# Expert weight slices as two 1 MB transfers each, gate and up read in runs of 2 KB, and a gather that reads contiguous token columns

## Chip, cores and metric

The kernel runs on one core of one Trainium2 chip. The metric is the device time of one execution in microseconds (us), lower is better. The median of three runs of the kernel before is 1991.88 us (1989.06 to 1994.02).

## What is computed

One inference step of a two-layer decoder (`DEPTH = 2`, `D_MODEL = 1024`) in float32, for 256 prompt tokens and 32 sample tokens, 288 rows in all. Each layer has a recurrent mixer, a cross-attention into 256 memory tokens and a mixture of experts, each followed by a layer norm. The change touches only the experts. There are 4 groups of 8 experts, and a token goes to 2 of the 32:

```python
def hier_moe(x, w_grp, b_grp, w_er, b_er, w_gate, w_up, w_down):
    xt = x.reshape(bsz * T, D)
    ...                                   # router: top-1 of 4 groups, top-2 of 8 experts
    for gi in range(N_GROUPS):
        hid = (jax.nn.silu(jnp.einsum('nd,edf->nef', xt, w_gate[gi]))
               * jnp.einsum('nd,edf->nef', xt, w_up[gi]))
        out = out + jnp.einsum('nef,efd->nd', hid * combine[:, gi, :, None], w_down[gi])
```

`w_gate` and `w_up` are 1024 x 512 per expert, `w_down` is 512 x 1024: 2 MB each, 96 matrices and 201 MB a layer, all of which are read.

## The kernel before

The program is written engine by engine in raw order: each engine has its own queue of instructions, and semaphores join them. SyncE (SP) issues nearly all transfers, in program order.

Experts are worked off in quads of 4. For each quad up to 32 tokens per expert are gathered: `gather(it)` multiplies X (tokens on the partitions) by a one-hot matrix `PG`, so that `XG` holds the 4 x 32 picked tokens with the model dimension on the partitions, in 8 slices (k = 0..7) of 128.
The weights of a quad come in 12 chunks of 2 MB (2,097,152 bytes): 4 of gate, 4 of up, 4 of down, each with a slice of all four experts. For gate and up a chunk holds 256 rows of the model dimension, which is two slices of 128. Before, a partition takes two neighbouring rows of each expert (4 KB in one run, `(j f)`), so slice j holds every second row, and `x_cols` takes every second column of X to match. For down a chunk holds 128 rows, 4 KB each, of the four experts.

Chunks land in a ring of 8 slots (`RING`), 6 of which are the slots of `W` and 2 are in `scr`. The first 8 chunks of a layer (gate and up of its first quad) are loaded ahead, at the end of the attention. After that SP waits for `chunk_done` of chunk c, which TensorE counts up after the last product with it, and issues chunk c + 8 into the same slot. TensorE waits for `chunk_in` of the slot before it uses a chunk (`experts`).

TensorE's order for a quad is: 4 gate chunks, the gather of the next quad, 4 up chunks, 3 scatter products, the transposes of the hidden rows, the other scatter products, the transposes of `PW`, and 4 down chunks. One round of this over 8 quads does for a layer with these inputs. Ahead of the first quad stand the router and `gather(0)`; after the last quad come the last scatter, the layer norm and, in layer 0, the input projections of layer 1, whose six first weight units (`W<-in_w_in_c`, 2 MB each in runs of 2 KB) SP issues right behind the last chunk of layer 0.

Of the kernel before, what the change touches and what calls it, by code (L numbers as in the profile page):

```python
# [10 lines left out]
P = 128  # L11
# [20 lines left out]
def build(nc, I, O):  # L32

    _, SEQ, D = I["x_prompt"].shape
    DB, DS, _ = I["x_sample"].shape
    NA, _, HEADS, DK, HDV = I["state_hgrn"].shape
    NC_, GDV = I["state_gla"].shape[0], I["state_gla"].shape[4]
    DEPTH, _, MEM, MH, MHD = I["cache_mem_k"].shape
    GROUPS, EPG, _, DE = I["w_gate"].shape[1:]
# [6 lines left out]
    ROWS = [P] * PT_ + [NS]  # L46
# [5 lines left out]
    QUAD = P // CAP  # L52
    QUADS = NE // QUAD
    RING = 8
    KK = 4
    CHUNKS = 3 * KK
# [14 lines left out]
    with ctx:  # L71
        sems = {}

        def S(name):
            if name not in sems:
                sems[name] = ctx.enter_context(nc.semaphore(name))
            return sems[name]

        def sb(name, shape, dt=F32):
            return ctx.enter_context(nc.sbuf_tensor(name, shape, dt))  # L80
# [13 lines left out]
        X = sb("X", [P, TT, D])  # L94
# [39 lines left out]
        for l in range(2):  # L134
            r, nv = Region(), DVC[l] * P
            m = dict(q=r.take(HEADS, NT), k=r.take(HEADS, NT), b=r.take(HEADS, NT),
                     g=r.take(HEADS * DVC[l], NT), v=r.take(TT, HEADS * nv),
                     qkd=r.take(2 * NT), kexp_all=r.take(DB * P),
                     o=r.take(KC, NT), ktok=r.take(TT, P), sq=r.take(DVC[l], NT), rs=r.take(NT),
                     s1=r.take(nv), sf=r.take(nv), dec=[r.take(DB + PT_), small[:, :, :].rearrange("p a b -> p (a b)")[:, 0:DB + PT_]],  # L140
                     s0=r.take(DB, nv))
# [73 lines left out]
        def ring_slot(l, c):  # L215

            s = c % RING
            return (END[l] - SLOTS + s) % SLOTS if s < SLOTS else s

        def chunk(l, c):  # L220

            s = ring_slot(l, c)
            return W[:, s, :] if s < SLOTS else EXTRA[:, s - SLOTS, :]
# [68 lines left out]
        def count_at(name, l, n):  # L292
# [2 lines left out]

        LNS = 3 * DEPTH
        mem_src = I["mem_prompt"][0].rearrange("(i p) d -> p i d", p=P)
        expert_rows = [I["w_gate"].rearrange("l g (h e) (k p j) f -> (l g h) k p e (j f)", e=QUAD, p=P, j=2),
                       I["w_up"].rearrange("l g (h e) (k p j) f -> (l g h) k p e (j f)", e=QUAD, p=P, j=2),
                       I["w_down"].rearrange("l g (h e) (k p) d -> (l g h) k p e d", e=QUAD, p=P)]  # L300

        block = ctx.enter_context(nc.Block())

# [4 lines left out]
        def _(sp):  # L308
# [14 lines left out]
            n = 0  # L323
            rm1 = None
            for l in range(DEPTH):
# [34 lines left out]
                def load_chunk(c, quad):  # L360

                    m, k = c % CHUNKS // KK, c % KK
                    dst = chunk(l, c).rearrange("p (e n) -> p e n", e=QUAD)
                    sp.dma_start(dst, expert_rows[m][quad][k]).then_inc(S(f"chunk_in{c % RING}_{l}"), 16)  # L364

                caches = [I[name][l, b].rearrange("(i p) h d -> p i (h d)", p=P) for name in ("cache_mem_k", "cache_mem_v") for b in range(DB)]
                for i in range(2 * DB):
# [14 lines left out]
                for c, n in enumerate(range(end - SLOTS, end)):  # L382
                    used(n)
                    load_chunk(c, l * QUADS)
                    if n + 1 == UNIT[l, "mo0"]:

                        sp.wait_ge(S("memv_out"), 16 * (l + 1))
                        sp.wait_ge(S("oa_ready"), count_at("oa_ready", l, TT))
                        for x in range(SLOTS, RING):
                            load_chunk(x, l * QUADS)  # L390
# [4 lines left out]
                with sp.Fori(0, rm1 * (QUADS // 2) + (QUADS // 2 - 1)) as ii:  # L395
                    for c in range(2 * CHUNKS):
                        sp.wait_ge(S(f"chunk_done{l}"), ii * (2 * CHUNKS) + (c + 1))
                        load_chunk(c + RING, (ii * 2 + (c + RING) // CHUNKS) % QUADS + l * QUADS)
# [133 lines left out]
        def _(pe):  # L532
# [256 lines left out]
            def moe(l):  # L789
# [32 lines left out]

                def x_cols(t, k):

                    return X[0:ROWS[t], t, k // 2 * (2 * P):(k // 2 + 1) * (2 * P)].rearrange("t (p j) -> t p j", j=2)[:, :, k % 2]

                def gather(it):

                    pe.wait_ge(S(f"pg_part{l}"), it * TT + TT)
                    for k in range(KC):  # L830
                        for t in range(TT):
                            last = mm(ps[:, k // 4, (k % 4) * P:(k % 4 + 1) * P], x_cols(t, k),  # L832
                                      PG[0:ROWS[t], t, :, :].rearrange("p j c -> p (j c)"), start=(t == 0), stop=(t == TT - 1))
                        if k == 3:
                            last.then_inc(S(f"xg_ps0{l}"), 1)
                    last.then_inc(S(f"xg_ps1{l}"), 1)

                gather(0)
                def experts(c, it2, banks, x):

                    pe.wait_ge(S(f"chunk_in{c % RING}_{l}"), it2 * (2 * CHUNKS // RING * 16) + (c // RING + 1) * 16)
                    w = chunk(l, c).rearrange("p (e a n) -> p e a n", e=QUAD, n=HALF)
                    k0 = c % KK * (2 // len(banks))
                    for a in range(2):
                        bank = banks[a % len(banks)]
                        k = k0 + (a if len(banks) == 1 else 0)
                        for j in range(QUAD):
                            last = mm(ps[j * CAP:(j + 1) * CAP, bank, :], x[:, k, j * CAP:(j + 1) * CAP], w[:, j, a, :],  # L849
                                      start=(k == 0), stop=(k == x.shape[1] - 1))  # L850
                    last.then_inc(S(f"chunk_done{l}"), 1)
# [3 lines left out]
                with pe.Fori(0, rm1 + 1) as rd:  # L855
                    with pe.Fori(0, QUADS // 2) as pp:
                        for odd in range(2):
                            it = rd * QUADS + (pp * 2 + odd)
                            it2, c0 = rd * (QUADS // 2) + pp, odd * CHUNKS
                            pe.wait_ge(S(f"xg_a{l}"), it + 1)  # L860
                            pe.wait_ge(S(f"xg_d{l}"), it + 1)
                            pe.wait_ge(S(f"ht{l}"), it + 1)
                            for c in range(KK):
                                experts(c0 + c, it2, [2], XG)
                            gather(it + 1)
                            pe.wait_ge(S(f"h_ready{l}"), it + 1)
                            for c in range(KK, 2 * KK):
                                experts(c0 + c, it2, [3], XG)
                            pe.wait_ge(S(f"y_sb{l}"), it + 1)
                            pe.wait_ge(S(f"pwt_sb{l}"), it + 1)  # L870
                            scatter(it, range(0, 3))

                            pe.wait_ge(S(f"h_ready{l}"), it + 2)
                            for f in range(DE // P):
                                last = tr(ps[:, 2, f * P:(f + 1) * P], HS[:, f * P:(f + 1) * P], ident)
                            last.then_inc(S(f"ht_ps{l}"), 1)
                            scatter(it, range(3, SCATTERS))

                            pe.wait_ge(S(f"acc{l}"), it * SCATTERS + SCATTERS)
                            pe.wait_ge(S(f"pw_part{l}"), it * TT + TT)  # L880
                            for t in range(TT):
                                last = tr(ps[:, 6, cols(t)], PW[0:ROWS[t], t, :, :].rearrange("p j c -> p (j c)"), ident[0:ROWS[t], 0:ROWS[t]])
                            last.then_inc(S(f"pwt_ps{l}"), 1)
                            pe.wait_ge(S(f"ht{l}"), it + 2)
                            for c in range(2 * KK, CHUNKS):
                                experts(c0 + c, it2, [4, 5], HT)
# [608 lines left out]
```

## Time and profile before

| | |
|---|---|
| median of 3 runs | 1991.88 us (1989.06 to 1994.02) |
| profiled execution, its own time | 1992.93 us |
| its span (first to last instruction) | 1991.2 us |
| TensorE busy | 1569.8 us (79%) |
| VectorE / ScalarE / GpSimd busy | 463.3 / 288.1 / 112.2 us |
| moved by DMA | 535.09 MB, mean 269 GB/s |
| mean granted TensorE clock | 0.856 of full speed |

Matmuls are pipelined, so a busy TensorE is not a TensorE at its peak. The mean DMA rate is over stages that differ much: the two stages of experts take about 45% of the span and move three quarters of the bytes.

### The profile page before, as it was taken

The numbers are of one execution on the slowest core, as the hardware profiler recorded it, in microseconds if no ns is written. First come the engines' busy times: TensorE is split into PE (matmuls) and PEld (weight loads), VectorE is DVE, ScalarE is ACT, GpSimd is POOL, SyncE is SP. The second block draws the span as 40 slices with busy tenths as digits, with TensorE's granted clock in tenths as the row PEclk, the third lists the DMA queues.
The fourth block names the chain that finished last, engine by engine and source line by source line (L and its number), as shares of the span: only waits on it lengthen the run. The fifth ranks groups of instructions, "written<-read, shape, count | busy, mean of one in ns | idle before, by whom it ended". The sixth has DMA issues, their size and how long they took to land.

```text
span 1991.2 us, 20594 instructions
## 1 busy us (share of the span) xinstructions
PE 1569.8 (79%) x8446; PEld 839.8 (42%) x8446; DVE 463.3 (23%) x993; ACT 288.1 (14%) x522; POOL 112.2 (6%) x234
## 2 busy tenths in 40 slices
PE   8997899786977676777599878997869776767763
PEld 6766447535322221222275664475453222212221
DVE  0347401333111001111410664004231110111104
ACT  1233102301000000000122321123010000000000
POOL 3122100000000000000010221000000000000000
PEclk9986899885988888888799668998858888888886
DMA  9431434581999999999924223335918999999993
GB/s 336 150 125 46 142 106 157 182 340 62 360 409 410 410 410 410 410 410 410 347 85 136 89 80 116 144 118 199 358 65 329 409 410 409 410 409 410 410 410 128
DMA packets 167244, 535.09 MB, mean 269 GB/s; under 512 B 5582, under 2 KB 23054, under 8 KB 167184
## 3 DMA queue, kind: packets, MB, share of 16 engines
q1 hardware_dynamic: 162752, 519.98, 67.6%
q0 software_dynamic: 2704, 7.98, 1.3%
q10 hardware_dynamic: 1728, 6.29, 0.9%
q8 instruction: 42, 0.69, 0.1%
q14 instruction: 18, 0.15, 0.0%
HBM read 521.75 MB, written 12.49 MB: 268 GB/s over the span
## 4 chain that ended last, share of the span: by engine, by line
PE 50%; DMA 25%; SPq 13%; DVE 8%; ACT 2%; issue 2%; DVEq 0%; ACTq 0%; POOL 0%
SPq L364 12%; PE ps L557 11%; DMA W<-in_w_gate 9%; DMA scr<-in_w_gate 8%; PE ps L603 6%; PE ps L849 6%; PE ps L832 6%; PE ps L592 6%; DMA scr<-in_w_down 2%; DMA scr<-in_w_up 2%; PE ps L685 2%; PE ps L572 2%; DVE scr L1226 2%; PE ps L704 1%; DMA W<-in_w_up 1%
## 5 line engine op out<-in xcount | busy, mean ns | idle before, releaser
L849 PE MATMUL ps<-W,scr 128*32 128x512 f32 x2304 | 335.6, 729 | 130.9 <-DMA W<-in_w_gate 85.7
L557 PE MATMUL ps<-XT,W 128*128 128x288 f32 x896 | 225.1, 415 | 3.0 <-ACT XT L953 2.8
L849 PEld LDWEIGHTS ps<-W,scr 128*32 128x32 f32 x2304 | 75.3, 125 | 357.1 <-issue 181.0
L557 PEld LDWEIGHTS ps<-XT,W 128*128 128x128 f32 x896 | 173.5, 194 | 53.3 <-ACT XT L953 4.1
L1436 DVE TENSOR_TENSOR scr<-scr,ps 128x512 f32<-128x512 f32 x16 | 11.0, 688 | 744.0 <-PE ps L849 744.0
L832 PE MATMUL ps<-scr,X 128*128 128x128 f32 (+1 forms) x864 | 173.7, 335 | 9.1 <-DVE scr L1404 9.1
L849 PE MATMUL ps<-scr 128*32 128x512 f32 x768 | 117.3, 741 | 77.0 <-DMA scr<-in_w_gate 34.5
L832 PEld LDWEIGHTS ps<-scr,X 128*128 128x128 f32 (+1 forms) x864 | 134.3, 211 | 65.2 <-issue 27.1
L592 PE MATMUL ps<-W,scr 128*128 128x512 f32 x256 | 110.3, 593 | 1.6 <-ACT scr L981 1.6
L849 PEld LDWEIGHTS ps<-scr 128*32 128x32 f32 x768 | 23.9, 120 | 155.0 <-DMA scr<-in_w_gate 51.0
L815 PE MATMUL ps<-scr 128*128 128x512 f32 x144 | 82.4, 689 | 2.4 <-ACT scr L1117 2.2
L592 PEld LDWEIGHTS ps<-W,scr 128*128 128x128 f32 x256 | 48.5, 190 | 62.2 <-issue 60.3
L603 PE MATMUL ps<-W,scr 128*128 128x512 f32 x128 | 61.0, 638 | 9.6 <-DVE scr L1254 9.6
L1295 DVE COPY scr<-ps 128x512 f32<-128x512 f32 x36 | 24.9, 692 | 169.8 <-PE ps L704 169.2
L1414 DVE TENSOR_TENSOR scr<-scr,ps 128x512 f32<-128x512 f32 x72 | 49.5, 687 | 56.9 <-PE ps L815 56.9
L603 PE MATMUL ps<-W,XT 128*128 128x512 f32 x128 | 61.5, 642 | 1.5 <-ACT XT L1088 1.5
L1109 ACT ACT_TABLE_LOAD x16 | 20.5, 1283 | 283.7 <-PE ps L849 283.7
L1101 ACT ACTIVATE scr<-ps 128x512 f32<-128x512 f32 x18 | 10.8, 597 | 332.5 <-PE ps L849 292.7
L815 PEld LDWEIGHTS ps<-scr 128*128 128x128 f32 x144 | 27.8, 226 | 58.5 <-issue 38.0
L476 POOL TENSOR_TENSOR GB<-scr 128x128 f32<-128x128 f32 (+1 forms) x28 | 13.4, 477 | 652.4 <-DVE scr L1194 627.8
L550 PE MATMUL ps<-masks,X 128*128 128x128 f32 (+1 forms) x144 | 23.6, 316 | 27.9 <-DVE X L1289 16.0
L603 PEld LDWEIGHTS ps<-W,scr 128*128 128x128 f32 x128 | 25.9, 205 | 43.8 <-issue 32.6
(286 smaller groups left out, 1514.2 us busy)
## 6 DMA issues: line engine op xcount, KB each, us to landing
W<-in_w_gate SPq DMA_DIRECT2D x48, 2048.0 KB, 23.7
W<-in_w_up SPq DMA_DIRECT2D x48, 2048.0 KB, 23.9
W<-in_w_down SPq DMA_DIRECT2D x48, 2048.0 KB, 23.9
scr<-in_w_up SPq DMA_DIRECT2D x16, 2048.0 KB, 23.9
scr<-in_w_gate SPq DMA_DIRECT2D x16, 2048.0 KB, 23.5
scr<-in_w_down SPq DMA_DIRECT2D x16, 2048.0 KB, 23.9
scr<-in_cache_mem_k SPq DMA_DIRECT2D x16, 1024.0 KB, 7.4
scr<-in_cache_mem_v SPq DMA_DIRECT2D x16, 1024.0 KB, 6.6
```

Source lines behind the costliest of these rows:

```text
L364: sp.dma_start(dst, expert_rows[m][quad][k]).then_inc(S(f"chunk_in{c % RING}_{l}"), 16)
L557: last = mm(bank[:, 0:NT], w[:, k, c * P:(c + 1) * P], XT[:, k, :], start=(k == 0), stop=(k == KC - 1))
L572: last = mm(bank[:, :], XT[:, k, cols(c)], w[:, k, :], start=(k == 0), stop=(k == KC - 1))
L592: last = mm(bank, memT[:, k, c * P:(c + 1) * P], w[:, k, :], start=(k == 0), stop=(k == KC - 1))
L603: last = mm(ps[:, 2 * t + j, :], src[:, k, cols(t)], w[j][:, k, :], start=(k == 0), stop=(k == KC - 1))
L685: last = mm(ps[:, b // per, (b % per) * nv:(b % per + 1) * nv], m["kexp"][:, b, :], m["v"][0:NS, 2, h * nv:(h + 1) * nv], start=True, stop ...
L815: last = mm(ps[:, 7 - n % 2, :], PWT[:, cols(t)], Y[:, j * HALF:(j + 1) * HALF], start=True, stop=True)
L832: last = mm(ps[:, k // 4, (k % 4) * P:(k % 4 + 1) * P], x_cols(t, k), PG[0:ROWS[t], t, :, :].rearrange("p j c -> p (j c)"), start=(t == 0) ...
L849: last = mm(ps[j * CAP:(j + 1) * CAP, bank, :], x[:, k, j * CAP:(j + 1) * CAP], w[:, j, a, :], start=(k == 0), stop=(k == x.shape[1] - 1))
L1226: tell(red(m["st"][0:R, t, 0:C], ms.rearrange("p l t -> p t l"), AX.X, ALU.add), S("st_ready"))
L1295: tell(cp(dst[:, 2 * j:2 * j + 2, :].rearrange("p c m -> p (c m)"), ps[:, j, :]), S("kt_d"))
L1414: ins = tt(a, a, ps[:, bank, :], ALU.add)
```

## The change

Every chunk becomes two transfers of 1 MB. For gate and up, transfer j brings rows 128 j to 128 j + 127 of the 256, so that a partition takes one row of 2 KB of each of the four experts, and the two halves land interleaved in the slot in the layout as before. For down, transfer j brings two of the four experts, in runs of 4 KB as before. The semaphore of a chunk counts 32 instead of 16. The gather reads 128 neighbouring columns of X for slice k.

```diff
-        expert_rows = [I["w_gate"].rearrange("l g (h e) (k p j) f -> (l g h) k p e (j f)", e=QUAD, p=P, j=2),
-                       I["w_up"].rearrange("l g (h e) (k p j) f -> (l g h) k p e (j f)", e=QUAD, p=P, j=2),
-                       I["w_down"].rearrange("l g (h e) (k p) d -> (l g h) k p e d", e=QUAD, p=P)]
+        expert_rows = [I["w_gate"].rearrange("l g (h e) (k j p) f -> (l g h) k j p e f", e=QUAD, p=P, j=2),
+                       I["w_up"].rearrange("l g (h e) (k j p) f -> (l g h) k j p e f", e=QUAD, p=P, j=2),
+                       I["w_down"].rearrange("l g (h j e) (k p) d -> (l g h) k j p e d", j=2, e=QUAD // 2, p=P)]
...
                     m, k = c % CHUNKS // KK, c % KK
-                    dst = chunk(l, c).rearrange("p (e n) -> p e n", e=QUAD)
-                    sp.dma_start(dst, expert_rows[m][quad][k]).then_inc(S(f"chunk_in{c % RING}_{l}"), 16)
+                    for j in range(2):
+                        dst = chunk(l, c).rearrange("p (e j n) -> p j e n", e=QUAD, j=2)[:, j]
+                        if m == 2:
+                            dst = chunk(l, c).rearrange("p (j e n) -> p j e n", j=2, e=QUAD // 2)[:, j]
+                        sp.dma_start(dst, expert_rows[m][quad][k][j]).then_inc(S(f"chunk_in{c % RING}_{l}"), 16)
...
                 def x_cols(t, k):

-                    return X[0:ROWS[t], t, k // 2 * (2 * P):(k // 2 + 1) * (2 * P)].rearrange("t (p j) -> t p j", j=2)[:, :, k % 2]
+                    return X[0:ROWS[t], t, k * P:(k + 1) * P]
...
-                    pe.wait_ge(S(f"chunk_in{c % RING}_{l}"), it2 * (2 * CHUNKS // RING * 16) + (c // RING + 1) * 16)
+                    pe.wait_ge(S(f"chunk_in{c % RING}_{l}"), it2 * (2 * CHUNKS // RING * 32) + (c // RING + 1) * 32)
```

On SP's queue, this is the order before at the end of the attention of layer 0 and the start of the experts' loop (the loads ahead, then the loop's first chunk; ISA and REGISTER_ALU rows are arithmetic on the quad's address and on the count that is waited for):

```order
-L364 DMA W<-in_w_gate 128x4x1024 x4
-L364 DMA scr<-in_w_up 128x4x1024 x2
-L364 DMA W<-in_w_up 128x4x1024 x2
-L392 TENSOR_LOAD rounds
-L392 ISA x2
-L395 UNCONDITIONAL_BRANCH
-L395 ISA
-L364 ISA
-L364 DMA W<-in_w_down 128x4x1024
-L397 REGISTER_ALU
```

And this is the same place of the changed kernel, where the numbers of the lines are higher by 3:

```order
+L367 DMA W<-in_w_gate 128x4x512 x8
+L367 DMA scr<-in_w_up 128x4x512 x4
+L367 DMA W<-in_w_up 128x4x512 x4
+L395 TENSOR_LOAD rounds
+L395 ISA x2
+L398 UNCONDITIONAL_BRANCH
+L398 ISA
+L367 ISA
+L367 DMA W<-in_w_down 128x2x1024
+L367 ISA
+L367 DMA W<-in_w_down 128x2x1024
+L400 REGISTER_ALU
```

Each chunk has two issues, back to back, in place of one; no chunk has changed its place. On TensorE's queue no instruction has moved or been added.

## Rows read from the trace of the kernel before

**Rows 1.** The page, part 2: DMA share and rate in 40 slices.

```profile
DMA  9431434581999999999924223335918999999993
GB/s 336 150 125 46 142 106 157 182 340 62 360 409 410 410 410 410 410 410 410 347 85 136 89 80 116 144 118 199 358 65 329 409 410 409 410 409 410 410 410 128
```

**Rows 2.** Windows of the experts' stages: stretch, busy times, clock, DMA share, GB/s.

```profile
core 0: us, PE busy (x) PEld busy (x) DVE busy (x) ACT busy (x) POOL busy (x), PEclk, DMA share, GB/s
520.00:560.00 40.00, 35.65 (x239) 14.58 (x235) 6.91 (x16) 4.51 (x6) 0.00 (x0) 0.91 1.02 409
650.00:700.00 50.00, 35.96 (x212) 13.62 (x204) 5.07 (x9) 4.10 (x5) 0.00 (x0) 0.87 1.03 410
...
1520.00:1560.00 40.00, 35.96 (x247) 14.88 (x243) 6.91 (x16) 4.51 (x6) 0.00 (x0) 0.91 1.03 409
...
1900.00:1930.00 30.00, 22.43 (x144) 9.66 (x136) 0.00 (x0) 1.88 (x2) 0.00 (x0) 0.90 1.02 409
```

**Rows 3.** The chain that ended last, layer 0: start us, us, what.

```profile
482.10 15.06 PE ps L832 x48
...
498.14 9.44 PE ps L849 x64
```

**Rows 4.** The same chain at the end of layer 0's experts.

```profile
932.12 24.43 DMA scr<-in_w_down
...
956.60 3.39 PE ps L849 x16
...
987.18 23.02 PE ps L557 x86
```

**Rows 5.** The page, part 6: issues, KB each, median us to landing.

```profile
W<-in_w_gate SPq DMA_DIRECT2D x48, 2048.0 KB, 23.7
...
scr<-in_w_gate SPq DMA_DIRECT2D x16, 2048.0 KB, 23.5
```

**Rows 6.** SP's queue in order of time: start us, us, issues.

```profile
502.06 6.09 SPq L364 DMA_DIRECT2D W<-in_w_down  x4
```

**Rows 7.** Line L364 (chunk issues): duration ns min/median/max, first and last start.

```profile
L364 SPq DMA_DIRECT2D W<-in_w_gate x48: 372/4692/10370, 401.6 to 1875.8; - x48
L364 SPq DMA_DIRECT2D W<-in_w_down x48: 372/4718/10378, 502.1 to 1916.8; - x48
```

**Rows 8.** SP's waits: us in total, times, longest us.

```profile
SPq L364 <- PE ps L849: 246.9, 87, 20.5
```

**Rows 9.** Windows of transfers alone: stretch, clock, DMA share, GB/s.

```profile
10.00:18.00 8.00, 1.00 1.04 387
...
404.00:406.00 2.00, 1.00 1.03 422
...
940.00:950.00 10.00, 0.83 1.03 411
...
960.00:970.00 10.00, 0.98 1.04 387
970.00:980.00 10.00, 0.53 1.04 387
261.00:265.00 4.00, 1.00 1.04 399
245.00:247.00 2.00, 1.00 1.05 406
```

**Rows 10.** Windows inside gathers (line L832): PE, PEld busy (count touching the window), clock.

```profile
482.48:482.90 0.42, 0.42 (x4) 0.42 (x3) 0.50 0.00 0
...
508.60:509.07 0.47, 0.47 (x5) 0.47 (x4) 1.00 1.00 410
509.07:509.27 0.20, 0.20 (x3) 0.08 (x1) 1.00 1.07 430
```

**Rows 11.** Windows inside line L772, attention products with contiguous operands.

```profile
378.37:379.86 1.49, 1.49 (x9) 1.49 (x8) 0.50 0.00 0
395.62:396.29 0.67, 0.67 (x8) 0.67 (x7) 1.00 0.99 410
```

**Rows 12.** The gather's and L772's windows as wholes.

```profile
482.10:497.20 15.10, 15.05 (x48) 11.40 (x48) 0.50 0.00 0
507.60:516.40 8.80, 8.76 (x48) 6.75 (x48) 1.00 1.03 411
...
395.40:399.24 3.84, 3.83 (x32) 3.65 (x32) 1.00 0.35 140
```

## Prediction

> **What bounds the kernel now.** I read the page's slices first. In slices 11 to 18 (counted from 0) and again in 31 to 38 the DMA engines are full and move 409 to 410 GB/s; nowhere else does that last [rows 1]. These are the two stages of experts. The windows there show what the page's shares hide: DMA share 1.02 to 1.03 (transfers overlap a little), while TensorE is busy 36 us of 50 [rows 2]. So in these stages the weights set the time, and TensorE has slack.
>
> The chain that ended last gives the borders of such a stage. In layer 0 it is held by TensorE and VectorE until the gather of the first quad, L832, 482.10 to 497.16 us, then by the first chunks [rows 3]. SP issues the first chunk of the stream at 502.06 [rows 6], when chunk 0 has been used. The last chunk lands at 932.12 + 24.43 = 956.55 [rows 4]. A layer has 96 chunks (64 gate issues, so 192 chunks over both layers) [rows 5]; 8 are loaded ahead, 88 are in the stream. 88 x 2.097 MB at 410 GB/s are 88 x 5.115 = 450.1 us, against 454.5 us from issue to landing. The stage's length is bytes over rate, plus 4.4 us for the first and last transfer. What precedes the first issue, and what follows the last landing, adds to it one to one.
>
> **Part 1: runs of 2 KB for gate and up.** Of the 88 chunks in a layer's stream 28 are gate, 28 up and 32 down. Down keeps its 4 KB runs. The question is what 56 chunks per layer cost in 2 KB runs. The trace has a long stream of such runs on the same queue, right behind the last chunks: the units of w_in_c. From 940 to 950 us (4 KB) the rate is 411 GB/s, from 960 to 980 (2 KB) it is 387, with the DMA share at 1.04; the first units of the kernel, also 2 KB, give 387 again [rows 9]. Full engines, fewer bytes: so it is the run that costs, not a gap. A chunk takes 2.097/0.387 = 5.419 us in place of 5.115, 0.304 us more; 2 x 56 x 0.304 = **+34.0 us**.
>
> From both sides: shorter bursts of 2 KB runs reach 399 to 406 GB/s, but a 4 KB transfer alone reaches 422 as well [rows 9]. Like for like, 406 against 422 is 0.196 us a chunk, 22 us in all; the most favourable reading, 406 against the 410 of the stream, is 0.050 us, 6 us in all. The other end is 387 against 411, 0.317 us, 36 us. I take 387 against 410, since those are the rows with many transfers in flight, as in this stream. The bursts have rows 4 KB apart in memory, w_in_c over 12 KB; the new slices lie back to back, which is why the lower end stays in the range.
>
> The Trainium skill speaks against this price: "DMA: Bandwidth & Descriptors", section Specifications, puts the run needed for line rate at 512 B, so that 2 KB would cost nothing and the sum would be 0. The same page, "Why small descriptors are slow", has some 3 beats of overhead a packet; as an estimate that is 67 beats per 64, against 131 per 128 for 4 KB, 2.3%, or 13 us over the 112 chunks. The rows above show 5.9% between the rates.
>
> **Part 2: two transfers per chunk.** SP issues 176 more transfers in the two streams. The shortest issue takes 0.37 us, the median 4.7 us [rows 7], which is the pace of the engines: SP stands in the issue until the queue has room. Two issues of 0.37 fit in 5.1 us seven times, and they are covered by that back-pressure; with the cover gone they would cost 176 x 0.37 = 65 us. Behind the issue stand only further chunks and, at the end, the w_in_c units. Queue depth: a chunk lands 23.7 us after its issue [rows 5], so 4 to 5 transfers are in flight. If the limit is a number of transfers, halves leave about 12 us in the queue. SP waits for `chunk_done` up to 20.5 us [rows 8], longer than that; but SP waits there only when all 8 slots are issued and unused. With a shorter queue the other slots are still to be issued while TensorE is busy elsewhere, and the engines run dry only when 8 chunks (41 us) have landed unused, before as after. So 0. From above: if all of the 4.4 us left over in a stream were a price per transfer (0.05 us), doubling the number would add 4.4 us a layer, 8.8 us.
>
> The chunks ahead (8 x 0.3 = 2.4 us later) are hidden: slices 9 and 29 show DMA at 62 and 65 GB/s [rows 1] before the first is used at 498.14 [rows 3].
>
> **Part 3: the gather.** Only `gather(0)` of each layer is on the path, 15.06 us [rows 3]; the other gathers lie in TensorE's slack. At first sight a contiguous X pays there: a gather at clock 1.00 takes 8.76 us for 48 products, 183 ns each, while L772, with contiguous operands of the same shape, takes 3.83 us for 32, 120 ns [rows 12]. At that ratio gather(0) would drop by 15.05 x (1 - 120/183) = 5.2 us, 10.4 us over both layers. But closer windows say where the 183 comes from. Each window of [rows 10, 11] runs from the start of one load to the start of another, and its count takes in a load that is still under way at its beginning. At full clock, four strided loads start in the 0.47 us within the 128-row tiles, 117 ns each, against 0.67/6 = 112 ns for contiguous ones. The time goes at the change from 128 rows to 32 (and back): 0.20 us in which the loader is busy for 0.08. At clock 0.50 (1.2 GHz), at which gather(0) runs, two strided loads start in 0.42 us, 210 ns each, and seven contiguous ones in 1.49 us, 213 ns each: no difference. The row changes stay. I take 0, and 10.4 us as the far end.
>
> **Sum.** 34.0 + 0 + 0 = +34 us on the profiled execution's 1992.9 us (span 1991.2 and 1.7 around it): 2027 us. It stands 1.05 us above the median, so the median forecast is 1991.9 + 34 = **2026 us**.
>
> **The rivals.**
> *The 2 KB run costs nothing (ends on the other side: not slower).* Place: the 112 chunks. For it: 399 to 406 in bursts, and slices that are contiguous in memory, unlike w_in_c's rows. Against it: 387 in both long streams and full engines in each. It gives 1991.9 us; it decides from 405.7 GB/s on (0.054 us a chunk, 6 us, the 0.3% that measurement of this kernel can tell from no change). By the skill's 512 B this is what would happen. Chance 0.05.
> *A mild price,* as in the bursts like for like: +13 to +22 us, 2005 to 2014 us. Chance 0.10.
> *The strided load is what makes the gather slow.* Then 34 - 10.4 = +24, 2016 us. For it: 183 against 120 ns. Against it: the closer windows. Chance 0.06. With the free run as well it is 1981 us, the only way that I see to faster; 0.02.
> *Halves cost more:* 34 + 8.8 = +43, 2035 us, or worse if the queue runs dry in TensorE's pauses. Chance 0.09.
> *As forecast,* +28 to +38: 0.68.
>
> **Range and chances.** 2008 to 2037 us holds the forecast, the strided case, most of the mild and of the costlier case, about 0.85. Slower by over 0.3% (6 us): 0.92; within 0.3%: 0.05; faster: 0.03.
>
> **What would show it.** Right: the experts' windows at a DMA share of 1.03 to 1.04 with about 387 GB/s in gate and up and 410 in down, mean near 395; the stream's start unmoved near 502 us and its end at about 974 us; issues of some 2.5 us; gather(0) at 14 to 15 us. Wrong: windows at 405 or more; a DMA share under 1.00, which would mean a dry queue; gather(0) near 10 us.

## The result and the profile after

The changed kernel takes 2020.48 us (median of 4 runs, 2015.84 to 2021.68), against 1991.76 us before: 28.7 us or 1.4% slower, ratio 1.014 with a 95% interval of 1.012 to 1.0161. A second set of runs gave 2021.45 against 1992.62 us, ratio 1.0147 (1.0131 to 1.0163). The forecast was 2026 us, in a range of 2008 to 2037.

The page of the changed kernel, part 2, answers to [rows 1]:

```profile
DMA  9432335491999999999923324244909999999993
GB/s 342 153 108 64 122 109 190 161 355 33 396 396 396 392 391 396 396 396 390 377 84 129 108 85 131 104 170 166 361 36 385 396 396 391 392 396 396 395 390 153
```

The engines are as full as before, and the plateaus are at 390 to 396 GB/s where they were at 409 to 410. Windows of the changed kernel (columns as in [rows 2]) show the two kinds of runs apart:

```profile
410.00:420.00 10.00, 9.82 (x16) 4.24 (x17) 0.00 (x0) 1.61 (x3) 3.83 (x3) 0.69 1.05 387
...
600.00:650.00 50.00, 37.73 (x231) 13.59 (x223) 6.90 (x16) 3.49 (x5) 0.00 (x0) 0.83 1.04 396
650.00:700.00 50.00, 33.64 (x194) 11.89 (x195) 0.76 (x2) 3.50 (x4) 0.00 (x0) 0.80 1.04 390
...
950.00:960.00 10.00, 9.90 (x66) 2.73 (x59) 2.56 (x4) 0.60 (x1) 0.00 (x0) 0.89 1.03 411
```

The chunks loaded ahead, all gate and up (410 to 420 us), move at 387, the last down chunks (950 to 960) at 411, and a stretch with both lies between. TensorE has slack as before, so the rate sets the length. Its chain at the two ends of layer 0's stage:

```profile
480.46 15.06 PE ps L835 x48
...
496.50 9.58 PE ps L852 x64
506.08 8.44 PE ps L835 x48
```

```profile
952.62 19.06 DMA scr<-in_w_down
...
971.72 1.97 PE ps L852 x16
```

And SP's queue at the start of the two streams of the changed kernel:

```profile
500.41 6.80 SPq L367 DMA_DIRECT2D W<-in_w_down  x8
```

```profile
1510.29 7.04 SPq L367 DMA_DIRECT2D W<-in_w_down  x8
```

The first gather takes 15.06 us, as before. The first issue comes at 500.41 us and the last landing at 952.62 + 19.06 = 971.68: a stream of 471.3 us against 454.5, +16.8 [rows 4, 6]. With the same marks the whole execution divides into five stretches. (Layer 1 before: first issue 1501.51, last landing 1955.88; changed: 1510.29 and 1981.36. The third column is the second profile of the same changed kernel.)

| stretch, us | before | changed | changed again |
|---|---|---|---|
| start to first issue, layer 0 | 502.1 | 500.4 | 503.0 |
| stream of layer 0 | 454.5 | 471.3 | 471.3 |
| to first issue, layer 1 | 545.0 | 538.6 | 541.9 |
| stream of layer 1 | 454.4 | 471.1 | 471.1 |
| to the end | 35.3 | 32.7 | 32.8 |
| span | 1991.2 | 2014.1 | 2020.1 |

The streams cost 16.8 and 16.7 us, 33.5 in all, in both profiles. The rest is 10.6 us shorter in the first and 4.7 us in the second. The first profile is the fastest execution of its set (2015.84 us), the second (2021.82 us) lies near the median, and 33.5 - 4.7 is the distance of the medians.

### The profile page after: what moved, and what is told of

Its sections match the earlier page's. It is cut to its first block, busy times and chain, and to the rows that moved or that the text cites. A ratio compares the mean times of both kernels' runs of the same rounds, so it can differ in the third digit from the quotient of the medians.

```text
span 2014.1 us, 21026 instructions
## 1 busy us (share of the span) xinstructions
PE 1596.6 (79%) x8446; PEld 852.9 (42%) x8446; DVE 462.2 (23%) x993; ACT 288.0 (14%) x522; POOL 112.3 (6%) x234
## 4 chain that ended last, share of the span: by engine, by line
PE 48%; SPq 27%; DMA 11%; DVE 8%; ACT 3%; issue 3%; DVEq 0%; ACTq 0%; POOL 0%
SPq L367 27%; PE ps L560 11%; PE ps L606 6%; PE ps L595 5%; PE ps L835 5%; PE ps L852 5%; DMA scr<-in_w_gate 3%; DMA W<-in_w_gate 3%; PE ps L575 2%; DMA scr<-in_w_down 2%; PE ps L688 2%; PE ps L707 1%; DVE scr L1229 1%; PE ps L775 1%; DVE scr L1228 1%
## 5 line engine op out<-in xcount | busy, mean ns | idle before, releaser
L852 PE MATMUL ps<-W,scr 128*32 128x512 f32 x2304 | 343.1, 742 | 139.1 <-DMA W<-in_w_gate 92.1
L835 PE MATMUL ps<-scr,X 128*128 128x128 f32 (+1 forms) x864 | 199.7, 373 | 9.2 <-DVE scr L1407 9.2
L835 PEld LDWEIGHTS ps<-scr,X 128*128 128x128 f32 (+1 forms) x864 | 151.9, 239 | 75.1 <-issue 45.9
L818 PE MATMUL ps<-scr 128*128 128x512 f32 x144 | 76.0, 638 | 3.5 <-ACT scr L1120 2.3
L606 PEld LDWEIGHTS ps<-W,scr 128*128 128x128 f32 x128 | 25.8, 205 | 43.7 <-issue 32.5
## 6 DMA issues: line engine op xcount, KB each, us to landing
W<-in_w_gate SPq DMA_DIRECT2D x96, 1024.0 KB, 14.5
scr<-in_w_up SPq DMA_DIRECT2D x32, 1024.0 KB, 14.4
scr<-in_w_gate SPq DMA_DIRECT2D x32, 1024.0 KB, 14.4
```

The source lines that it names most:

```text
L606: last = mm(ps[:, 2 * t + j, :], src[:, k, cols(t)], w[j][:, k, :], start=(k == 0), stop=(k == KC - 1))
L818: last = mm(ps[:, 7 - n % 2, :], PWT[:, cols(t)], Y[:, j * HALF:(j + 1) * HALF], start=True, stop=True)
```

## The experiments

**Two transfers, 4 KB runs.** Everything as before, but each chunk in two transfers, two experts each:

```diff
-"l g (h e) (k p j) f -> (l g h) k p e (j f)"
+"l g (h j e) (k p r) f -> (l g h) k j p e (r f)", j=2, e=QUAD // 2, r=2
...
+                    for j in range(2):
+                        dst = chunk(l, c).rearrange("p (j e n) -> p j e n", j=2, e=QUAD // 2)[:, j]
```

> The kernel before, with every chunk as two transfers of 1 MB, but runs of 4 KB throughout (each transfer brings two of the four experts) and the gather with strided columns. My theory (the run of 2 KB is the price, the number of transfers costs nothing): the experts' windows stay at 409 to 410 GB/s, the time at 1992 us, within 4 us. Rival (the price is per transfer or the shorter queue): the windows fall towards 394 GB/s and the time rises by 20 to 34 us, to 2012 us or more.

Measured: 1993.43 against 1990.99 us, ratio 1.0011 (0.9998 to 1.0023). Its windows:

```profile
520.00:560.00 40.00, 35.82 (x243) 14.78 (x239) 6.90 (x16) 4.51 (x6) 0.00 (x0) 0.91 1.03 409
650.00:700.00 50.00, 36.97 (x205) 13.63 (x198) 5.61 (x10) 4.10 (x5) 0.00 (x0) 0.80 1.03 410
```

The rate is that of before, and the time is within the 4 us that were expected. Splitting the chunks costs nothing that can be told from noise.

**Four transfers, 4 KB runs.** One expert each, 512 KB, so that a price per transfer or a queue too shallow would show three times as large:

> The kernel before with every chunk as four transfers of 512 KB, one expert each, runs of 4 KB. My theory (transfers cost nothing while the queue is full): 409 to 410 GB/s, 1990 to 1994 us; a small price per transfer (528 more in the streams) would show here at three times the size of two halves. Rival (a queue that holds a number of transfers becomes too shallow and runs dry in TensorE's pauses): DMA share below 1.00 in windows and over 2000 us.

Measured: 1991.98 against 1992.62 us, ratio 0.9994 (0.9985 to 1.0003), windows at 408 to 410 GB/s and a DMA share of 1.03. The page shows what became of the queue:

```profile
650.00:700.00 50.00, 36.43 (x212) 13.91 (x212) 4.49 (x8) 4.10 (x5) 0.00 (x0) 0.86 1.03 409
```

```profile
W<-in_w_gate SPq DMA_DIRECT2D x192, 512.0 KB, 14.5
```

A gate transfer lands 14.5 us after its issue, against 23.7 [rows 5], but this is enough. At 1.28 us for 512 KB that is some 11 transfers under way, where there were 4 to 5: what the queue holds is no fixed number of transfers. Both rivals about transfers are out.

**2 KB runs, 4 KB apart.** The changed kernel, but transfer j brings row j of each pair of neighbouring rows, and the gather is strided as before:

```diff
-"l g (h e) (k j p) f -> (l g h) k j p e f"
+"l g (h e) (k p j) f -> (l g h) k j p e f"
```

> The changed kernel with the row pairs of before: transfer j of a gate or up chunk brings row j of each pair, so its 2 KB runs start 4 KB apart in memory, and the gather keeps its strided columns. My theory (length of the run, not where it lies): the same as the changed kernel, 386 to 388 GB/s in pure gate and up stretches, 2018 to 2023 us. Rival (the place in memory matters, adjacent runs are cheaper or dearer than spread ones): the rate differs by over 5 GB/s and the time by 8 us or more from the changed kernel.

Measured: 2017.27 against 1990.99 us, ratio 1.0132 (1.0115 to 1.0149). Its windows:

```profile
530.00:560.00 30.00, 24.43 (x145) 12.45 (x137) 0.00 (x0) 2.90 (x3) 0.00 (x0) 0.77 1.05 387
...
600.00:650.00 50.00, 42.83 (x227) 18.43 (x219) 6.90 (x16) 3.48 (x5) 0.00 (x0) 0.72 1.04 396
```

The same 387 and 396: where the runs lie, back to back, 4 KB apart or 12 KB apart as in the units of w_in_c, does not matter, their length does. The streams take 471.3 and 471.2 us here. This run also has the gather of before, so the slowdown needs no part of the gather's change. It is 3 us below the changed kernel and 1 us below the expected range, which the spread of either kernel covers.

**The gather alone.** Contiguous columns, weights as before (the slices then meet other rows of the weights; the amount of work is the same):

> The kernel before with only the gather changed to contiguous columns; the weights keep their order, so each slice of the gathered tokens meets the weight rows of another slice, and the output is of no use; the work is the same. My theory (a strided load costs nothing at half clock and 4% at full clock, and only the gather at half clock is on the path): 15.06 us for the first gather of each layer, 8.4 to 8.8 us for the others, 1988 to 1993 us. Rival (the strided load made it slow): the first gather at 10 us and 1981 us.

Measured: 1991.80 against 1990.99 us, ratio 0.9997 (0.9988 to 1.0007). Its chain:

```profile
479.95 15.06 PE ps L832 x48
...
505.49 8.44 PE ps L832 x48
```

The first gather takes 15.06 us at half clock as before, the second 8.44 at full clock, where it took 8.77. The rival (10 us, 1981) is out.

**8 KB runs.** If a run has a price, longer runs must be cheaper. Gate and up chunks of 512 rows of two experts, down chunks of 256 rows of two experts, TensorE using them as if nothing had changed:

```diff
-"l g (h e) (k p j) f -> (l g h) k p e (j f)", e=QUAD, p=P, j=2
+"l g (h x e) (k p j) f -> (l g h) x k p e (j f)", x=2, e=2, p=P, j=4
-"l g (h e) (k p) d -> (l g h) k p e d"
+"l g (h x e) (k p j) d -> (l g h) x k p e (j d)", x=2, e=2, p=P, j=2
```

> The kernel before with chunks of the same 2 MB cut otherwise: gate and up 512 rows of two experts, four neighbouring rows to a partition (8 KB runs), down 256 rows of two experts, two rows to a partition (8 KB runs). TensorE still uses each chunk as if it had the old layout, so the output is of no use; the bytes, chunks and products are the same. My theory (a fixed price per run, from 387 GB/s at 2 KB and 410 at 4 KB: about 9.5 ns a run and 75.2 ns per 2 KB on each of 16 engines): 310 ns a run, 422 GB/s in the experts' windows, the two streams 13 us shorter each, 1966 us. Rival (410 GB/s is a limit of memory or of the fabric, or a run is cut at 4 KB): no change, 1990 to 1994 us.

Measured: 2440.01 us. This total says nothing about the runs: with layer 0's values changed, more tokens fell to one expert in layer 1, which then took a second round over its weights (the page counts 288 chunk transfers where there were 192). Layer 0 is comparable:

```profile
600.00:650.00 50.00, 38.12 (x231) 14.39 (x231) 7.00 (x16) 4.51 (x6) 0.00 (x0) 0.86 1.01 421
...
850.00:900.00 50.00, 36.64 (x225) 13.02 (x227) 7.00 (x16) 2.63 (x4) 0.00 (x0) 0.85 1.01 422
```

That is 421 to 422 GB/s, as worked out from the two rates at 2 and 4 KB. The expected total of 1966 us is not tested by this run.

**16 KB runs.** A chunk is one whole expert matrix:

> As the kernel with runs of 8 KB, but one whole expert matrix a chunk, 16 KB runs (TensorE uses the chunks as if in the old layout, the output is of no use, and layer 1 may then take two rounds, so only layer 0's windows are read). By a fixed price of 9.5 ns a run and 75.2 ns per 2 KB: 611 ns a run, 429 GB/s. Rival (the runs are cut at some size, or another limit is near): 422 GB/s as with 8 KB.

Measured: 1954.34 us in one execution, in which layer 1 took one round. Its windows:

```profile
600.00:650.00 50.00, 37.14 (x239) 13.98 (x231) 6.91 (x16) 4.51 (x6) 0.00 (x0) 0.93 1.01 428
...
850.00:900.00 50.00, 32.71 (x209) 8.08 (x202) 6.90 (x16) 2.85 (x5) 0.00 (x0) 0.87 1.01 429
```

That is the 429 GB/s of a fixed price per run, and not the rival's 422. The total is that of a single execution and is not used.

**8 KB runs, computed rightly.** The chunks of a pair hold experts 0 and 1, and 2 and 3, of the same rows. TensorE waits for both and uses them together; slice order is by `(p j)` with j = 4, so the gather reads every fourth column of X, and the transposes every second column of the hidden rows.

> A version with 8 KB runs that computes the right thing: chunks in pairs (experts 0 and 1, experts 2 and 3, same rows), TensorE uses a pair at once, X and the hidden rows are read with strides of 4 and 2 columns. Streams at 421 GB/s: 12.3 us shorter each. The first chunk is given back one chunk's products later, at half clock 3.4 us a layer, and the last pair's products end 1.7 to 3.4 us later. Sum 1991 - 24.6 + 6.8 + 3.4 to 6.8 = 1977 to 1980 us. Rival (a stride of 16 bytes makes the gather slow): gather over 16 us at half clock, and up to 10 us more. Rival (pairs make TensorE give slots back too late): DMA share under 1.00 and no gain.

Measured: 1982.07 against 1992.62 us, ratio 0.9945 (0.9931 to 0.9959), a gain smaller than the streams promised and 2 us above the expected range. The lines of its gather show why, beside those of the changed kernel and of the one before (duration ns min/median/max):

```profile
L832 PEld LDWEIGHTS ps<-scr,X x864: 302/328/332, 480.4 to 1923.5; 128*128 128x128 f32 x115, 32*128 32x128 f32 x58
```

```profile
L835 PEld LDWEIGHTS ps<-scr,X x864: 181/192/338, 480.5 to 1950.6; 128*128 128x128 f32 x115, 32*128 32x128 f32 x58
```

```profile
L832 PEld LDWEIGHTS ps<-scr,X x864: 189/196/336, 482.1 to 1925.4; 128*128 128x128 f32 x115, 32*128 32x128 f32 x58
```

A load with a step of four floats takes 328 ns, where a contiguous one takes 192 and one with a step of two 196 (medians). No load with a step of four is under 302 ns, whatever the clock. The first gather and the second:

```profile
480.40 16.02 PE ps L832 x48
...
506.45 15.43 PE ps L832 x48
```

Each later gather takes 15.4 to 15.6 us, like the second. Two windows of the second:

```profile
506.40:510.00 3.60, 3.60 (x13) 3.12 (x13) 1.00 1.03 432
512.00:522.00 10.00, 9.88 (x30) 7.57 (x30) 0.50 1.01 422
```

It starts at full clock, where 12 products start in 3.6 us (the window also touches a 13th), 300 ns each where 183 were usual [rows 12]; then the granted clock falls to 0.50 and the rest runs at 330 ns each. The step is what costs, and the fall of the clock adds little: as an estimate, 48 products at 300 ns would make 14.4 us at full clock throughout, against 8.8 before. At half clock throughout, as in the first gather, the step costs 1 us (16.02 against 15.06). So the rival about the stride was right. The other rival, a dry queue, shows at the start of the stage alone, around and behind the second gather, and is gone in the version with the copy:

```profile
520.00:560.00 40.00, 36.80 (x238) 14.59 (x238) 6.87 (x16) 4.51 (x6) 0.00 (x0) 0.88 0.93 379
```

TensorE was busy 43 us of 50 in the middle of the stage, and at its end the last products follow one another with no wait for a transfer: the end was set by TensorE.

**With a copy of X.** ScalarE writes X once per layer in the gather's order, into XT (free after the router's products) and a spare tile:

```diff
+                act.wait_ge(S("logits"), count_at("logits", l, 1))
+                for t in range(TT):
+                    src = X[0:ROWS[t], t, :].rearrange("t (k p j) -> t k j p", p=P, j=4)
+                    fn(XP[t][0:ROWS[t], :].rearrange("t (k j p) -> t k j p", p=P, j=4), src, ACT.Copy).then_inc(S("xp_ready"), 1)
...
-                    return X[0:ROWS[t], t, k // 4 * (4 * P):(k // 4 + 1) * (4 * P)].rearrange("t (p j) -> t p j", j=4)[:, :, k % 4]
+                    return XP[t][0:ROWS[t], k * P:(k + 1) * P]
```

> The right version with 8 KB runs, and in addition ScalarE copies X once per layer into the order in which the gather reads it, while VectorE works on the router, so that the gather's columns are contiguous. In the version without the copy a gather took 15.4 us at full clock, against 8.8 before. My theory (the step of 16 bytes is what costs TensorE, and TensorE then gave slots back late at both ends of the stage): gathers of 8.4 us at full clock and 15.1 at half, DMA share 1.01 and 421 GB/s, the stream's end one pair's products after its last landing, 1972 to 1977 us. Rival (the copy delays the router or the first gather): the first gather starts 2 us or more later, and the time stays near 1980 us.

Measured: **1970.74 against 1992.45 us, ratio 0.9894 (0.9879 to 0.9909)**, the fastest version that computes the reference, 1 us below the expected range. The expectation's "15.4 us at full clock" was mistaken, as the windows above show: most of such a gather ran at half clock. Here a gather takes 8.51 us at full clock, the engines are full at the start of the stage as well (pairs of chunks alone do not run them dry), and the end waits for a transfer again:

```profile
911.00:920.00 9.00, 8.51 (x48) 6.50 (x48) 1.00 1.01 421
```

```profile
520.00:560.00 40.00, 30.91 (x208) 12.78 (x201) 6.88 (x16) 4.51 (x6) 0.00 (x0) 0.91 1.01 420
```

```profile
911.94 33.02 DMA scr<-in_w_down
...
945.09 5.12 PE ps L851 x32
```

The stream of layer 0 runs from 502.84 to 944.96 us, 442.1 us in place of 454.5.

**8 KB for gate and up only,** down in single chunks of 4 KB runs:

> As the version with the copy, but runs of 8 KB for gate and up alone, in pairs of chunks; down keeps chunks of 4 KB runs that are used one by one. Streams: 56 of 88 chunks at 421 GB/s and 32 at 410, so 8 us shorter each in place of 12; the last chunk's products are those of one chunk, 1.7 us less at each end of stage than with pairs. I expect 1977 us, within 4; 2 to 6 us above the version with 8 KB runs everywhere. Rival (what pairs cost at the ends outweighs the runs of down): this one is the faster.

Measured: 1978.72 against 1992.45 us, ratio 0.9938 (0.9923 to 0.9954), windows at 416 to 418 GB/s. It is 8.0 us above the version with 8 KB everywhere, more than the 2 to 6 us expected and about what the runs of down are worth (64 chunks x (5.115 - 4.981) = 8.6 us; the streams differ by 9.2). The rival is out. What pairs cost at the end of a stream does show, but not in the total. Layer 0's end here:

```profile
926.05 25.03 DMA scr<-in_w_down
...
951.12 1.97 PE ps L854 x16
```

The products behind the last landing take 1.97 us, against 5.12 with pairs, and much the same in layer 1. But the stretches from the start to the first stream and from there to the second are 4.0 us longer together than in the version with the copy; why is not shown.

**The changed kernel again:**

> The changed kernel once more, with more rounds, to size the distance. The two streams of experts should be 16.7 us longer each, as in its first profile, so 33 us. If the rest of the program is untouched, the median is 2024 to 2026 us; if the rest gains, as in the first profile (there 10 us outside the streams, half of it in the first head of layer 1's mixer, where the clock was granted), 2017 to 2021 us. I expect the streams fixed and the rest to differ from run to run by up to 6 us, with a median of 2020 us.

Measured: 2021.45 us; streams of 471.3 and 471.1 us. The streams are fixed, as expected, and the rest moves between executions.

## Why the prediction was right, point by point

*Runs of 2 KB (+34.0).* Right in mechanism and size: 387 GB/s in gate and up, 411 in down, and +33.5 us in the streams, twice. A stream was to grow by 17.0 us and grew by 16.7 to 16.8. The two favourable readings, that the bursts at 399 to 406 count or that adjacent slices are cheaper, are refuted by the windows and by the run with rows 4 KB apart. So is line rate from 512 B on, the rule of the Trainium skill's "DMA: Bandwidth & Descriptors", Specifications, that gave 0. The 3 beats a packet of the same page of the Trainium skill ("Why small descriptors are slow") gave 13 us as an estimate; the runs show 2.6 times that.

*Two transfers (0).* Right. Two and four transfers of 4 KB runs leave rate and time as they were. The upper end, 8.8 us, was too careful: with four transfers it would have been 26 us, and the run shows none of it. The prediction left open whether the queue's limit is a number of transfers; the run with four transfers shows that it is not.

*The gather (0).* Right: 15.06 us before and after. The first reading, 183 against 120 ns a product, would have given a gain of 10.4 us that is not there; the closer windows inside the gather decided it.

*The rest (0).* The sum has no term for the rest of the program, and this is what was off: -10.6 us in one profile and -4.7 in the other. The loads ahead apart, no transfer and no instruction differs there; the clock does. Two places show it. In the first head of layer 1's mixer, before and changed, in stretches of 15 us that start at about the same instruction:

```profile
1105.00:1120.00 15.00, 15.00 (x47) 12.10 (x46) 9.44 (x26) 4.76 (x9) 3.33 (x9) 0.50 0.26 83
```

```profile
1118.30:1133.30 15.00, 12.33 (x71) 10.09 (x71) 13.45 (x32) 5.59 (x11) 6.96 (x19) 0.88 0.39 118
```

Before, TensorE did 47 products there at clock 0.50, after, 71 at 0.88. And in the last scatter of the kernel, at a clock of 0.64 and of 1.00 (5.78 and 3.93 us):

```profile
1959.65:1965.43 5.78, 5.78 (x12) 2.24 (x16) 2.06 (x3) 1.45 (x2) 0.00 (x0) 0.64 0.00 0
```

```profile
1984.47:1988.40 3.93, 3.93 (x12) 1.38 (x16) 2.06 (x3) 1.45 (x2) 0.00 (x0) 1.00 0.00 0
```

That the clock was granted differently in these places is shown; that the shifted streams are what moved it is only argued. Single executions of the kernel before scatter over 1988 to 1996 us, so one profile could differ by 4.7 us by accident. The medians do not: in all three comparisons of 2 KB runs the upper end of the interval (32.1, 32.5 and 29.7 us) lies below the 33.5 us of the streams. Part of the gain has a fixed place: the stretch behind the last landing takes 32.7 to 32.8 us in the three profiles with 2 KB runs, and 34.4 to 35.5 in the four with 4 KB runs throughout (before, two and four transfers, the gather alone). It is not the short run as such, since the version with 8 KB for gate and up alone has 32.8 there too. The cause of the gain stays open. It brought the result to the lower edge of the "+28 to +38" of the forecast; the prediction did not foresee it.

## What to carry to other kernels

Where DMA share is 1.0 and more, ask for the rate of the run length in use: GB/s of a long stretch with many transfers in flight is the price, and two lengths give the price of one more run. The length of a contiguous run counts, not the number of transfers that carry it while the queue is kept full, and, at the three spacings seen here, not where the run lies. Before a slow product is put down to its access pattern, look inside the group: here its mean held the changes from 128 rows to 32, not the stride.

## What the runs showed of the hardware

*A price per run.* At 2, 4, 8 and 16 KB runs the engines moved 387, 410, 421 and 428 GB/s. On one of 16 engines these are 84.7, 159.8, 311 and 613 ns a run: 75.2 ns per 2 KB and 9.5 ns for each run, which gives 310 and 611 for the last two. The pages count one packet a run: 167,244 packets before, and 73,727 fewer with 16 KB runs; 192 chunks of 128 runs in place of 512 make 73,728. How the data lie in SBUF is no part of the price: the 2 KB runs of w_in_c land side by side, those of the changed kernel interleaved, and both streams move 387 GB/s.

*A stride of 8 bytes is nearly free for a stationary float32 operand, one of 16 bytes is not:* 192 ns contiguous, 196 with a step of two, 328 with a step of four (medians; most loads of the first two ran at full clock). At half clock a contiguous load takes up to 338 ns, and none with a step of four takes over 332, so there the step costs the load nothing. By the Trainium skill, "Advanced Engine Details and Errata", SBUF Cachelines, two accesses must fall on one 16-byte line for full rate; at full clock the loads agree on both sides of that.

*The clock can fall within a slow group.* With the step of four, the gather looked at above began at clock 1.00 with 300 ns a product, and the clock fell to 0.50 while it ran, with 330 ns a product; in the last version the same gathers stay at 1.00. In the changed kernel, too, some gathers of the stage ran at clock 0.50 (three of eight in layer 0, 15 us each), hidden by the stream.

*A change in the number of rows* between neighbouring products adds 0.20 us at full clock to the 0.117 us from one product to the next of the same shape [rows 10]: 48 products at this pace and the 15 changes of a gather make 8.6 of its 8.76 us. It is so with contiguous operands as well: the gather of the version with the copy still takes 8.5 us for 48 products.
